# Low-rank attention: two key tiles of the values product side by side, denominators summed on GpSimd

**Profiler page.** One profiled execution on the slowest core, in us unless ns is written; L12 is line 12 of the kernel. 1 busy time (PEld: TensorE's weight loads), 2 busy tenths in 40 slices (PEclk: granted clock), 3 DMA queues, 4 the chain that ended last, 5 costly groups with the idle time before them and its releaser, 6 DMA issues. The chain is left out here.

```text
span 4251.1 us, 52298 instructions
## 1 busy us (share of the span) xinstructions
PE 3960.6 (93%) x21143; PEld 3108.9 (73%) x21143; DVE 2076.3 (49%) x3243; ACT 1273.2 (30%) x2169; POOL 512.9 (12%) x601
## 2 busy tenths in 40 slices
PE   7989999988999999989996999899878999999997
PEld 5989556766877789856675998687655788887875
DVE  3566566332122357556535332584664556553344
ACT  3235443231111042544323333312453211112241
POOL 1010210102222110021012111200202100000011
PEclk9999999999999999999997999999999999999998
DMA  6100000458787431000025996212001211112111
GB/s 257 35 21 1 17 0 1 181 205 323 276 284 275 147 139 40 1 17 1 1 104 224 339 344 226 75 50 85 7 1 70 79 45 50 47 48 85 49 56 60
DMA packets 73879, 453.34 MB, mean 107 GB/s; under 512 B 8000, under 2 KB 12624, under 8 KB 57680
## 3 DMA queue, kind: packets, MB, share of 16 engines
q1 hardware_dynamic: 56960, 389.73, 24.4%
q0 software_dynamic: 13088, 47.19, 4.0%
q10 hardware_dynamic: 3632, 13.63, 0.8%
HBM read 394.95 MB, written 55.57 MB: 106 GB/s over the span
## 5 line engine op out<-in xcount | busy, mean ns | idle before, releaser
L2362 PEld LDWEIGHTS psum<-words,words 128*128 128x128 f32 x4096 | 510.9, 191 | 10.4 <-issue 9.1
L2362 PE MATMUL psum<-words,words 128*128 128x160 f32 (+1 forms) x4096 | 512.2, 287 | 1.6 <-DVE words L398 0.9
L682 PE MATMUL psum<-words,words 128*128 128x512 f32 x1104 | 439.4, 398 | 14.9 <-DVE words L725 8.6
L683 PE MATMUL psum<-words,words 128*128 128x512 f32 x1104 | 440.4, 399 | 0.0
L684 PE MATMUL psum<-words,words 128*128 128x512 f32 x1104 | 435.7, 395 | 0.0
L682 PEld LDWEIGHTS psum<-words,words 128*128 128x128 f32 x1104 | 210.2, 190 | 68.5 <-DVE words L725 9.8
L1666 PE MATMUL psum<-words,words 128*128 128x428 f32 (+1 forms) x720 | 251.9, 350 | 5.1 <-DVE words L1764 5.1
L1370 PE MATMUL psum<-words 128*128 128x512 f32 (+1 forms) x504 | 252.2, 582 | 0.0
L1667 PE MATMUL psum<-words,words 128*128 128x428 f32 (+1 forms) x720 | 248.2, 345 | 0.0
L1668 PE MATMUL psum<-words,words 128*128 128x428 f32 (+1 forms) x720 | 247.8, 344 | 0.0
L703 ACT ACTIVATE words<-words 128x1024 fp32r<-128x1024 f32 x69 | 73.1, 1060 | 576.5 <-DMA words<-in_w_up 373.2
(11 more groups left out here) (441 smaller groups left out, 7798.8 us busy)
## 6 DMA issues: line engine op xcount, KB each, us to landing
words<-in_w_gate SPq DMA_DIRECT2D x32, 2048.0 KB, 7.5
words<-in_w_up SPq DMA_DIRECT2D x32, 2048.0 KB, 12.0
words<-in_w_down SPq DMA_DIRECT2D x32, 2048.0 KB, 11.9
words<-in_ada_w SPq DMA_DIRECT2D x24, 2048.0 KB, 14.8
words<-in_w_in SPq DMA_DIRECT2D x55, 512.0 KB, 3.5
words<-in_w_up SPq DMA_DIRECT2D x44, 512.0 KB, 3.5
words<-in_w_down SPq DMA_DIRECT2D x44, 256.0 KB, 2.6
words<-in_x SPq DMA_DIRECT2D x2, 5120.0 KB, 22.4
```

The lines of the kernel that those rows point to most:

```text
L682: pe.matmul(out, hi[:, j, w], S.parts[0](kt, t0, nt), start=(kt == 0), stop=False)
L683: pe.matmul(out, hi[:, j, w], S.parts[1](kt, t0, nt), start=False, stop=False)
L2362: mm = pe.matmul(k.bank[m % 2][:, u * W:(u + 1) * W], ring[:, side[j], w0:w0 + P], xgT[:, j, kt, 0:W], start=(kt == 0), stop=(kt == KD - 1))
```

**Old kernel.**

| what | us |
|---|---|
| median of three executions | 4259.08 (4254.61 to 4271.76) |
| the profiled execution, its own time | 4252.91 |
| its span | 4251.1 |
| TensorE busy in the span | 3960.6 (93%) |
| VectorE, ScalarE, GpSimd busy in the span | 2076.3, 1273.2, 512.9 |
| values products (L1370), 480 passes of 512 columns | 244.6 busy |
| exact scores, 240 each: L1360, L1361, L1362 | 186.8, 96.1, 95.5 busy |
| exponentials (L1418), 240 of 128x512 | 143.2 busy |
| key remainders on VectorE, first head (L1470, 96x1280) | 1.49 each |
| key remainders on GpSimd, other heads (L1433, 96x1280) | 2.93 each |
| GpSimd addition of 128x512 elsewhere in the program (L597) | 1.28, median of one |

**Task.**

```python
def mla_block(qn, qr, kn, kr, v):
    s = (jnp.einsum('bqhd,bkhd->bhqk', qn, kn) + jnp.einsum('bqhr,bkr->bhqk', qr, kr)).astype(jnp.float32) * MLA_SCALE
    p = jax.nn.softmax(s, axis=-1).astype(v.dtype)
    return jnp.einsum('bhqk,bkhd->bqhd', p, v)
...
# first layer, and without the context's queries (a_c) the second
a_l = mla_latent(qn_l, qr_l, jnp.concatenate([kn_c, kn_l], axis=1),
                 jnp.concatenate([c_kr, kr_l], axis=1), jnp.concatenate([va_c, va_l], axis=1))
a_c = mla_block(qn_c, qr_c, kn_c, c_kr, va_c).reshape(b, n_ctx, MLA_WIDTH)
```

**Modification.**

- A values product uses 64 columns of values only. Even key tiles write to the lower 64 partitions of the output bank and odd ones to the upper 64. They are issued in batches of up to four key tiles, one step after the batch's last exact scores; the ring of exponentials grows from four to seven.
- The denominators are no longer in the values tile. GpSimd adds up a unit's exponentials, one addition for each step after the first, and TensorE multiplies the sum by 64 columns of ones, into partitions 0 to 63 of the bank in whose partitions 96 to 127 the shift row now lands. The shift product is no longer rounded, and has 32 columns of ones.
- ScalarE copies the lower half of the output, VectorE adds the upper half and multiplies by the reciprocal. These outputs of a unit stand at fixed steps of the next one.
- The remainders of all heads go to VectorE; GpSimd writes the row of ones under the keys directly.

```diff
-    H, R, LAG, ROW = 6, 4, 2, MLA_ROW
+    H, R, LAG, ROW, BATCH = 6, 7, 1, MLA_ROW, 4
...
+    when = []
+    for u in range(N):
+        short = u + 1 < N and units[u + 1][3] <= CT
+        when.append(max(begin[u + 1] + (2 if short else 4), when[-1] + 4 if when else 0))
+    whole = {when[u]: u for u in range(N)}
+    lower = {when[u] + 1: u for u in range(N)}
+    out_at = {when[u] + 2 + half: (u, half) for u in range(N) for half in range(2)}
+    END = when[-1] + 4
...
-                pe.matmul(k.bank[M_BANK][:, 0:n], k.ones[:, :].bitcast(F32R), flat(spread[:, u % 2, 0:n // P, :]),
-                          start=True, stop=True).then_inc(m_full, 1)
+                pe.matmul(k.bank[M_BANK][ROW:P, 0:n], k.ones[:, 0:32], flat(spread[:, u % 2, 0:n // P, :]),
+                          start=True, stop=True, skip_group_check=True).then_inc(m_full, 1)
...
-                pe.wait_ge(p_set, x + 1)
-                pe.matmul(k.bank[O_BANK[u % 2]][:, 0:n], V[:, 6 * t + h, :], pt[:, x % R, 0:n],
-                          start=(t == 0), stop=(t == keys - 1)).then_inc(d_done, 1)
+                pe.wait_ge(p_set, begin[u] + end)
+                for t in range(first, end):
+                    mm = pe.matmul(k.bank[O_BANK[u % 2]][64 * (t % 2):64 * (t % 2) + 64, 0:n], V[:, 6 * t + h, 0:64],
+                                   pt[:, (begin[u] + t) % R, 0:n], start=(t < 2), stop=(t >= keys - 2), skip_group_check=True)
+                mm.then_inc(d_done, 1)
+
+            def denominators(u):
+                n = units[u][2]
+                pe.wait_ge(summed, sums_in[u + 1])
+                if u:
+                    pe.wait_ge(rec_set, 2 * u)
+                pe.matmul(k.bank[M_BANK][0:64, 0:n], k.ones[:, 0:64], acc[:, u % 2, 0:n], start=True, stop=True,
+                          skip_group_check=True).then_inc(den_full, 1)
...
-            k.keep_busy(pe, 27, S_BANK[0])
+            for x in range(END):
+                if x < len(steps):
+                    u, t = steps[x]
+                    exact(x)
+                if x < len(steps):
+                    for p in share(u, t):
+                        rough(p)
+                if x in issued:
+                    values(issued[x])
+                if x in whole:
+                    denominators(whole[x])
+                if x < len(steps) and t == ripe(u) and u + 1 < N:
+                    shift_rows(u + 1)
+            k.keep_busy(pe, 20, S_BANK[0])
...
+            def lower_half(u):
+                n = units[u][2]
+                act.wait_ge(den_full, u + 1)
+                act.wait_ge(d_done, batch_of[begin[u + 1] - 1] + 1)
+                act.activation(acc[64:P, u % 2, 0:n], k.bank[O_BANK[u % 2]][0:64, 0:n], ACT.Copy).then_inc(low_set, 1)
...
+            for x, (u, t) in enumerate(steps):
+                if t == 0:
+                    continue
+                n = units[u][2]
+                pool.wait_ge(p_set, x + 1)
+                if t == 1 and u >= 2:
+                    pool.wait_ge(o_out, 2 * (u - 1))
+                if t > 1:
+                    pool.wait_ge(summed, sums_in[u] + t - 1)
+                total = pt[:, (x - 1) % R, 0:n] if t == 1 else acc[:, u % 2, 0:n]
+                pool.tensor_tensor(acc[:, u % 2, 0:n], total, pt[:, x % R, 0:n], ALU.add).then_inc(summed, 1)
...
+                dve.wait_ge(den_full, u + 1)
+                dve.reciprocal(rec[0:64, c], k.bank[M_BANK][0:64, c]).then_inc(rec_set, 1)
+                dve.wait_ge(low_set, u + 1)
+                both = acc[0:64, u % 2, c]
+                dve.tensor_tensor(both, k.bank[O_BANK[u % 2]][64:P, c], acc[64:P, u % 2, c], ALU.add).then_inc(joined, 1)
+                dve.wait_ge(joined, 2 * u + half + 1)
                 dve.wait_ge(rec_set, 2 * u + half + 1)
+                dve.tensor_tensor(to, both, rec[0:64, c], ALU.mult).then_inc(o_out, 1)
...
+            rest_at = {begin[first_of[h - 1]] + 7 + 2 * part: (h, part) for h in range(1, H) for part in range(2)}
...
+            for x in range(END):
+                if x in out_at:
+                    outputs(*out_at[x])
+                if x in rest_at:
+                    rests(*rest_at[x])
+                if x < len(steps):
+                    for p in share(*steps[x]):
+                        maximum(p)
```

More of the change, by code:

```diff
@@ L1289, in latent_attention @@
     o = V0 + 6 * NT
[L1290 to L1294, removed]
+    pt, rec, acc = k.at(o, R, 512), k.at(o + R * 512, 512), k.at(o + (R + 1) * 512, 2, 512)
+    o += (R + 3) * 512
+    pm, mx = k.at(o, 3, 4, 4), k.at(o + 48, 3, 4)
+    spread = k.at(o + 64, 2, 4, P)
+    assert o + 64 + 8 * P <= SEL0
     units = []
@@ L1307, in latent_attention @@
     S_BANK, C_BANK, O_BANK, M_BANK = (0, 1, 2), (3, 4), (5, 6), 7
+    batches = [(u, t, min(t + BATCH, units[u][3])) for u in range(N) for t in range(0, units[u][3], BATCH)]
+    batch_of = {begin[u] + t: i for i, (u, t0, t1) in enumerate(batches) for t in range(t0, t1)}
+    issued = {begin[u] + t1 - 1 + LAG: i for i, (u, t0, t1) in enumerate(batches)}
+    sums_in = [sum(units[v][3] - 1 for v in range(u)) for u in range(N + 1)]
+    added = lambda x: sums_in[steps[x][0]] + max(steps[x][1], 1)
+    when = []
[6 more added lines that the diff above has]
+    END = when[-1] + 4
     def ahead(u):
@@ L1327, in latent_attention @@
         hi_set, lo_act, lo_set, one_set, a_full, a_max, m_set, m_full, m_row = [sem() for _ in range(9)]
-        c_full, p_set, d_done, rec_set, o_out, own = [sem() for _ in range(6)]
+        c_full, p_set, d_done, rec_set, o_out, own, summed, den_full, low_set, joined = [sem() for _ in range(10)]
         @block.tensor
@@ L1362, in exact, with values @@
                 pe.matmul(to, k_lo[0:96, h % 2, key], q_hi[0:96, h % 2, t0:t0 + n], start=False, stop=True).then_inc(c_full, 1)
-            def values(x):
-                u, t = steps[x]
+            def values(i):
+                u, first, end = batches[i]
                 h, t0, n, keys = units[u]
-                if t == 0 and u >= 2:
+                if first == 0 and u >= 2:
                     pe.wait_ge(o_out, 2 * (u - 1))
-                pe.wait_ge(p_set, x + 1)
-                pe.matmul(k.bank[O_BANK[u % 2]][:, 0:n], V[:, 6 * t + h, :], pt[:, x % R, 0:n],
-                          start=(t == 0), stop=(t == keys - 1)).then_inc(d_done, 1)
+                pe.wait_ge(p_set, begin[u] + end)
[10 more added lines that the diff above has]
+                          skip_group_check=True).then_inc(den_full, 1)
             for p in range(upto[opening]):
@@ L1375, in _ @@
                 k.keep_busy(pe, 1, O_BANK[0])
-            pe.wait_ge(one_set, 1)
+            pe.wait_ge(one_set, 2)
             shift_rows(0)
             k.keep_busy(pe, 5, O_BANK[0])
[L1379 to L1384, removed]
-                    shift_rows(u + 1)
[L1386 to L1390, removed]
-            k.keep_busy(pe, 27, S_BANK[0])
+            for x in range(END):
[10 more added lines that the diff above has]
+                if x < len(steps) and t == ripe(u) and u + 1 < N:
+                    shift_rows(u + 1)
+            k.keep_busy(pe, 20, S_BANK[0])
         @block.scalar
@@ L1405, in shift_row @@
                 act.activation(q_hi[ROW:ROW + 1, h % 2, t0:t0 + n], k.bank[M_BANK][ROW:ROW + 1, 0:n], ACT.Copy).then_inc(m_row, 1)
+            def lower_half(u):
[3 more added lines that the diff above has]
+                act.activation(acc[64:P, u % 2, 0:n], k.bank[O_BANK[u % 2]][0:64, 0:n], ACT.Copy).then_inc(low_set, 1)
             operands(0)
-            for b in range(2):
-                act.wait_ge(one_set, 1)
-                ins = act.activation(k_hi[ROW:ROW + 1, b, :], one[ROW:ROW + 1, :], ACT.Copy)
             shift_row(0)
-            for x in range(len(steps)):
+            for x in range(END):
+                if x in lower:
+                    lower_half(lower[x])
+                if x >= len(steps):
+                    continue
                 u, t = steps[x]
@@ L1416, in _ @@
                 if x >= R:
-                    act.wait_ge(d_done, x - R + 1)
+                    act.wait_ge(d_done, batch_of[x - R] + 1)
+                    act.wait_ge(summed, added(x - R))
                 act.activation(pt[:, x % R, 0:n], k.bank[C_BANK[x % 2]][:, 0:n], ACT.Exp, scale=MLA_SCALE).then_inc(p_set, 1)
@@ L1425, in _ @@
         def _(pool):
[L1426 to L1435, removed]
+            for b in range(2):
+                pool.memset(k_hi[ROW:ROW + 1, b, :].bitcast(F32), 1.0).then_inc(one_set, 1)
+            for x, (u, t) in enumerate(steps):
+                if t == 0:
+                    continue
+                n = units[u][2]
[6 more added lines that the diff above has]
+                pool.tensor_tensor(acc[:, u % 2, 0:n], total, pt[:, x % R, 0:n], ALU.add).then_inc(summed, 1)
         @block.vector
@@ L1460, in outputs @@
                 c = slice(half * n // 2, (half + 1) * n // 2)
```

(31 more changed lines are left out.)

**Forecast.** TensorE was taken to bound the kernel, its 50 to 70 us gain taken back by a new wait for VectorE: second layer about +17 us, first +20, stage ends +4 each, less filler; 4290 us predicted, range 4215 to 4335.

**Outcome.** The edit cost 3.0% of the run time.

The kernel takes 4382.99 us after the change (median of four, 4372.96 to 4391.5) against 4258.33 before: 1.030 times as long, 95% interval 1.0281 to 1.032, that is 125 us more. The profiled execution took 4391.5 us.

The account below looks back on a forecast made before the run.

Parts of the forecast that it names:

- The wait itself: Long units: from step 5's maximum to the shift matrix VectorE needs 8.2 us, TensorE has about 4.9 us of work.
- The step that failed: Long units: some 19.8 us each against 18.7, or 21 to 23 where VectorE also takes over the remainders.
- 17 + 20 + 8 us and a shorter filler: Second layer about +17 us, first about +20, ends of both stages +4 each, less the filler.
- The first layer: First layer's attention: about +20 us, and +4 us for the end of its stage.
- TensorE's gain: Each of 24 long units: TensorE alone would gain 2 to 3 us, some 50 to 70 us in all.
- The price of a pass: Values product: a 512-column pass side by side takes 0.21 us, half of the 0.43 us it takes alone.
- The other outcome: VectorE reaches its outputs earlier, shift wait under 2 us a unit: about 4215 us; chance of faster 0.23.

**Why the prediction had the direction and not the size.**

- **The main cause.** The change is 125 us slower mostly because VectorE's two outputs of the previous unit stand, in its program, ahead of the last maxima and the shift matrix of the next one. TensorE waits for that matrix 4.6 to 6.1 us in ten of the twelve long units of the second layer (54 of 289 us there, counting 2 us in an eleventh), and the wait brings its clock down. With the outputs alone moved behind the shift matrix the kernel took 4286.6 us, 96 us less, with VectorE's work unchanged. The second layer's attention was then back at 228 us against 226 before the change; what is left of the loss lies in the first layer.
- **The wait itself: right, and somewhat short.** The prediction set 8.2 us of VectorE's work from the maximum of step 5 to the shift matrix (its terms add up to 8.0) against 4.9 us of TensorE's, a wait of 3.3 us. The trace has 9.0 us (2101.96 to 2110.98) against 4.8 (2101.65 to 2106.44), and a wait of 4.6, as VectorE also starts 0.3 us behind. Where a remainder stands in between the wait is 6.0 to 6.1.
- **The step that failed.** "A long unit becomes some 19.8 us against 18.7; where VectorE also takes over the remainders, 21 to 23." The second layer's units with such a wait took 22.8 to 26.4 us, since the step counted the products behind the wait at full clock. The granted clock, as a share of 2.4 GHz, was 0.85 in this stage where it had been 1.00: behind the waits products that had started 0.24 us apart started 0.43 apart. With filler products ahead of the wait, and VectorE's work as it was, the clock was 0.99, eight of these ten units took 21.1 to 22.7 us, the other two about 24, and the whole 4346.0 us. So the clock cost at least 37 of the 125 us, 26 of them in the second layer, whose attention was forecast to grow by 17 us and grew by 63. The stated 4290 us lies even below the prediction's own terms, which (17 + 20 + 8 us and a shorter filler) add up to some 4300.
- **The first layer: mis-sized for the same reason and one more.** The forecast was +20 us and 4 for the end; the attention stage grew by 70, its clock falling from 0.99 to 0.85. Beside the shift wait (33 us) stands one that was not foreseen: the first values product of a head's first long unit waits for the output bank that the late outputs free (10 us). With the outputs behind the shift matrix, 31 of the 70 us are left there, and this second wait is 30 us. With those outputs moved forward again in these units alone it all but went (32.3 us ahead of the values to 2.4), but the idle time ahead of the rough scores rose from 0.7 to 14.8, the clock fell from 0.92 to 0.89, and the time stayed at 284 us. That VectorE has too much to do in these units fits this, but no run with less work for it was made, so it is not shown.
- **TensorE's gain: 2 to 3 us a unit were forecast; 1.4 to 1.8 came.** That two halves side by side halve the time was right: eight values passes took 1.77 us, 0.22 each, where a pass alone takes 0.43. The gain fell short by smaller sums: the denominators took 0.95 us and the shift product 0.98, where 0.34 had been, and each turn between wide and narrow products costs some tenths (0.32 us instead of 0.23 from the last wide product to the first narrow one, 0.53 instead of 0.43 for the last pair of narrow passes, 0.34 instead of 0.24 for the first wide product behind them). Where no wait for VectorE stood in a unit (the outputs and the remainders both behind the shift matrix) it took 17.2 us against 18.6 before. TensorE's busy time in the second layer, without filler, gives (219.8 - 198.3) / 12 = 1.8 us a unit for the run with filler ahead of the wait.
- **The price of a pass was right by luck.** The prediction took 0.21 us a pass from another product, whose sixteen passes lasted 3.35 us. Those passes ran four abreast, in 32-column parts, not two, and in a stretch at the lower clock (0.57 from 962 to 965 us); the two differences cancel. At a clock of 1.00 (955 to 962 us) the same product took 1.92 us, as its row of the trace before shows:

```profile
956.59 1.92 PE L276 MATMUL psum<-words,cond 128*32 128x512 f32 x16
```

- **The other outcome, 4215 us if VectorE reached its outputs early enough to keep the shift wait under 2 us,** did not come about: the outputs stood where the prediction placed them. The price is not borne out either. With the outputs later, and the shift wait at 2.1 us or less, the kernel took 4286.6 us; with the remainders moved too the shift wait in the second layer was gone, that layer's attention took 223 us, 3 less than before the change, and the whole 4295.8. Outputs earlier in all long units were not tried.
- **What the place costs by itself.** The kernel before, with nothing but its outputs moved to the same steps, lost 30 us: waits of 2.4 to 2.65 us, and a clock of 0.98 in the second layer of the one execution that was profiled. The change made the wait longer from both sides, by 1.2 us more work on VectorE (the additions, and multiplications slowed beside GpSimd) and 0.7 us less on TensorE, and by 1.5 us more with a remainder.

The second layer adds up: 226 us before, less 12 x 1.4 to 1.8 us of TensorE's gain, plus 53 us of shift wait, plus 26 us of clock, make 283 to 288 us; 289 were measured. The 26 us are the difference between two runs, so this checks the other terms and not the clock.

**What to carry to other kernels.**

Work that an engine does in program order belongs behind whatever another engine waits for next, above all where the waiting engine sets the pace: the same outputs cost 96 us two steps earlier. Price a new wait on TensorE twice, once for its length and once for the products behind it if the clock falls to half; the trace shows the second in the distance between starts, not in idle time. For the same reason look at the granted clock of a row before its time is used as a price. And where TensorE's work is cut, look at once for the engine that is next: here VectorE, 60% busy in the second layer's attention before, had no room at the one place that mattered.

**What the runs showed of the hardware.**

- Passes in the two halves of the array ran beside each other even where they did not alternate in the program: with two key tiles in one half and then two in the other, eight passes took 1.77 us, the same as in turn, while four passes in one half took 1.86. The Trainium skill, "TensorEngine Tiling (Array Packing)", Key Properties, says that tiles of the array work independently and in parallel; the traces agree.
- Sixteen passes of 128x512 in four 32-column parts of the array (L276 of the kernel before) took 1.92 us at a granted clock of 1.00, four starting together every 0.43 us, and 3.35 us where the clock was 0.57.
- TensorE's granted clock fell to its lower level, 1.2 GHz, in or behind all eleven shift waits of the changed kernel's second layer (2.1 us the first, 4.6 to 6.1 the others); the stage had 0.85. In the kernel before with its outputs moved back it fell behind two of ten waits of 2.4 to 2.65 us, and the stage had 0.98. With filler ahead of the wait it fell behind two of eleven waits of 0.6 to 2.1 us, and the stage had 0.99.
- VectorE's multiplication of two SBUF operands (L1505, 64x256) took 0.42 us in all 24 cases in which GpSimd was not adding, and 0.42 to 1.29 us, 0.89 on average, in the 24 in which it was; a remainder (L1514, 96x1280) took up to 2.59 us instead of 1.48. The addition L1502, with one operand in PSUM, took 0.42 to 0.43 us either way. The Trainium skill, "SBUF — State Buffer", Who interferes with whom, says that a VectorE instruction with two SBUF inputs contends with a GpSimd one that reads SBUF, and that one with a single SBUF input, outside the two-port modes, does not; this trace agrees. In one unit of the second layer (the multiplication at 2104.53 us) this lengthened the shift wait by 0.56 us (0.98 instead of 0.42).
